# Attention in two passes over the heads, with the feed-forward of seven blocks beside the second pass

## The chip, the cores and the metric

The kernel runs on the 8 cores of one Trainium2 chip. Two cores share a sequence of the batch: each works out keys, values and the recurrent state of all 8192 positions and owns every second block of 256 rows, so 16 query blocks, numbered 0 to 15. No data passes between cores. The metric is the device time of the slowest core in microseconds, less being better.

## The reference, cut to what matters

```python
h = rmsnorm(x, norm1_g) * (1 + sc1) + sh1              # adaLN, sc1 and sh1 from c @ w_ada
q, k, v, xr, gr = split(h @ w_in)                      # 8 heads of 64
q, k = rmsnorm(q), rmsnorm(k)
attn = moba_attention(q, k, v)   # per query: its own block of 256 keys, causal, and the 3 best past blocks
lru  = rg_lru(causal_dwconv(xr)) * gelu(gr)            # a scan over the sequence
mix  = concat(rmsnorm(lru), rmsnorm(attn))             # attn is normalised over all 8 heads
x  = x + g1 * (mix @ w_out)
h2 = rmsnorm(x, norm2_g) * (1 + sc2) + sh2
gate, val = split(causal_dwconv(h2 @ w_up), 2)         # 2 x 2816 features, 3 taps
x  = x + g2 * ((silu(gate) * val) @ w_down)
```

Since the norm of `attn` runs over all heads, the feed-forward of a query block can start only when all 8 heads of that block are done.

## The kernel before, in words

The program is written out by hand for each engine, in three stages with a wait for everything between them.

**Stage 1** (to about 750 us) makes q, k, v, the chosen blocks and the recurrence, and writes them to DRAM (`KT_s`, `QT_s`, `NS_s`, `V_s`, `LR_s`, `H_s`, `G_s`). The change doesn't touch it.

**Stage 2** is the attention. The keys that a query did not choose get a large negative number by 32 extra rows of the product. The work is a list of *steps* `(h, i, j)`: head, query block, 512 keys. Block `i` has `i + 1` steps, and the row `i = -1` stands for the 32 halo queries (the two rows ahead of each block, needed by the three taps of the feed-forward's convolution); it has 2. All steps of one `(h, i)` are a *turn*. A step is `qk` on TensorE (four products of 256 columns into one of three PSUM tiles `SB`), one exponential on ScalarE of 128x1024 (L1290, into `PP`), and `pv` on TensorE (eight products of 65 columns into `OB`, L1264). TensorE issues `qk(n + 2)` ahead of `pv(n)`. At a turn's end VectorE divides and sums squares, and GpSimd sends the result to `AT_s`. There are 8 x 138 = 1104 steps. Beside them VectorE makes the modulation (16 pieces of `w_ada`), and casts or scales `w_out` (4 pieces), `w_up` (22) and `w_down` (11); every piece is 1 MB, staged in two tiles `STG`, and a piece is asked for when the one two before it has been used. At the start of each head the keys, queries and values of the head after next are loaded (2.8 MB).

**Stage 3** is the feed-forward, block by block (`q`), 22 *units* (`m`) a block. A unit is 16 products of 258 columns into two of the three tiles `PU` (L1580), the first tap on ScalarE (L1706), two more on VectorE (L1794, L1795), Silu on ScalarE, the product of the halves on GpSimd, and 4 products of 512 columns into `PY` (L1590), which hold the sums of the whole block. In between stand the next block's attention norm (`an_tiles`), output projection (`wo_tile`, L1555) and second norm (`row_norm`, `h3_tiles`, `h3_evac`), all through one PSUM bank `PW`.

## Time and profile before

| | us |
|---|---|
| median of the 3 runs (3028.02 to 3110.15) | 3028.26 |
| the profiled execution | 3022.78 |
| its span, slowest core (core 1) | 3021.2 |
| granted TensorE clock, mean of core 1 | 0.966 |
| TensorE busy | 2680.2 (89%) |
| ScalarE busy | 2270.6 (75%) |
| VectorE busy | 1701.0 (56%) |

The profiled execution lies 1.6 us above its own span and 5.5 us below the median. The profile's busy time of TensorE counts each product's whole way through the array, so that neighbours overlap: it is no measure of how near the engine is to its limit. For that the distance from one group of products to the next is read.

### The profile page before, as it was taken

To read this page: it belongs to the slowest core of one execution; us is meant where nothing else is said; L and a number is where in the kernel's file an instruction comes from. 1 tells how busy PE (TensorE), PEld (TensorE's weight loads), DVE (VectorE), ACT (ScalarE), POOL (GpSimd) and SP (SyncE) were. 2 spreads that over 40 slices of the span, in tenths; PEclk is the share of its full clock that TensorE was granted. 3 is DMA by queue.
4 is the path that set the end of the run, shared out by engine and by line. 5 is a ranking of instruction groups with operands and counts; after the bars stand their busy time and mean duration, and the time that the engine had idled before them with its cause. 6 is when DMAs were issued, how large, how long until landed. Compare 5 with 4: busy or idle time off the path is not lost. (4 is left out here: it accounts for less than half of the span.)

```text
span 3021.2 us, 76363 instructions; the slowest of 8 cores (3009.5 to 3021.2 us)
## 1 busy us (share of the span) xinstructions
PE 2680.2 (89%) x26151; PEld 1795.4 (59%) x26151; DVE 1701.0 (56%) x4124; ACT 2270.6 (75%) x3364; POOL 563.3 (19%) x702
## 2 busy tenths in 40 slices
PE   5778888885599999999999996999999999999998
PEld 2444454443366666666666663666666666666676
DVE  2788888886133333122111132777777777777776
ACT  1889999995499989999999995555555555555554
POOL 0222222221010001111000010222222222222222
PEclk8999999997699999999999997999999999999999
...
GB/s 280 128 88 119 111 109 116 121 92 54 144 86 95 58 106 123 103 145 80 48 11 48 37 95 107 40 50 50 50 50 60 65 60 50 50 50 51 42 16 29
DMA packets 170517, 243.10 MB, mean 80 GB/s; under 512 B 12320, under 2 KB 134816, under 8 KB 168800
## 3 DMA queue, kind: packets, MB, share of 16 engines
...
q10 hardware_dynamic: 2448, 0.94, 0.2%
...
## 5 line engine op out<-in xcount | busy, mean ns | idle before, releaser
L1290 ACT ACTIVATE PP<-SB 128x1024 bf16<-128x1024 f32 (+1 forms) x1104 | 1007.9, 1107 | 54.7 <-PE SB L1231 40.1
L1580 PE MATMUL PU<-HT,WUP 128*128 128x258 bf16 x5632 | 700.3, 274 | 33.9 <-DVE ACC L1795 30.5
L1706 ACT ACTIVATE ACC<-PU,FCB,FCW 128x256 f32<-128x256 f32 x704 | 392.2, 563 | 445.5 <-PE PU L1580 444.8
L1580 PEld LDWEIGHTS PU<-HT,WUP 128*128 128x128 bf16 x5632 | 544.9, 98 | 204.7 <-issue 53.0
L1231 PE MATMUL SB<-HEAD 96*128 96x256 bf16 x4096 | 639.7, 276 | 9.3 <-issue 7.3
L1264 PE MATMUL OB<-HEAD,PP 128*128 128x65 bf16 x8576 | 450.5, 194 | 36.3 <-issue 4.2
L1264 PEld LDWEIGHTS OB<-HEAD,PP 128*128 128x128 bf16 x8576 | 360.4, 98 | 198.9 <-issue 183.9
L1794 DVE SCALAR_TENSOR_TENSOR ACC<-PU,FCW,ACC 128x256 f32<-128x256 f32 x704 | 336.4, 478 | 170.7 <-ACT ACC L1706 169.6
L1912 POOL TENSOR_TENSOR ACTT<-ACC 128x256 bf16<-128x256 f32 x352 | 260.7, 741 | 830.9 <-ACT ACC L1710 830.6
L1317 DVE RECIPROCAL RD<-OB 128x2 f32<-128x2 f32 x128 | 21.7, 170 | 654.4 <-PE OB L1264 653.9
L1795 DVE SCALAR_TENSOR_TENSOR ACC<-PU,FCW,ACC 128x256 f32<-128x256 f32 x704 | 340.2, 483 | 76.0 <-DVE ACC L1794 3.2
L1231 PEld LDWEIGHTS SB<-HEAD 96*128 96x128 bf16 x4096 | 329.2, 98 | 37.5 <-issue 5.8
L1399 POOL DMA_DIRECT2D AT_s<-AO x128 | 108.9, 851 | 927.2 <-DVE AO L1319 907.4
L1590 PE MATMUL PY<-HEAD,ACTT 128*128 128x512 bf16 x1024 | 252.0, 378 | 0.0
L338 PE MATMUL RING<-HT,WIN 128*128 128x512 bf16 x1024 | 237.9, 383 | 0.3 <-DVE WIN L771 0.3
L338 PEld LDWEIGHTS RING<-HT,WIN 128*128 128x128 bf16 x1024 | 100.5, 99 | 118.6 <-issue 5.8
L1590 PEld LDWEIGHTS PY<-HEAD,ACTT 128*128 128x128 bf16 x1024 | 98.4, 97 | 80.5
L1710 ACT ACTIVATE ACC<-ACC 128x256 f32<-128x256 f32 x352 | 143.1, 407 | 0.2
L814 DVE SCALAR_TENSOR_TENSOR XRC<-XRC,CW 128x512 f32<-128x512 f32 x192 | 136.3, 776 | 0.4
L1555 PE MATMUL PW<-WOUT,MIX 128*128 128x512 bf16 x512 | 124.2, 386 | 1.9 <-DVE XD L1773 1.9
L346 PE MATMUL RING<-HT,WIN 128*128 128x256 bf16 x1024 | 124.9, 276 | 0.0
L352 PE MATMUL RING<-WIN,HT 128*128 128x512 bf16 x512 | 119.4, 388 | 0.0
...
## 6 DMA issues: line engine op xcount, KB each, us to landing
...
```

Of the source, the lines that this page charges most:

```text
L338: ins = e.matmul(b[:], lhsT=WIN[:, kc, lo + c * 128:lo + (c + 1) * 128], rhs=HT[p % 2][:, kc, :], start=kc == 0, stop=kc == 7)
L814: ins = e.scalar_tensor_tensor(out=XC[:, c, :], in0=XR[:, c, j:j + 512], scalar=CW[:, c, j:j + 1], in1=XC[:, c, :], op0=ALU.mult, op1=ALU.add)
L1231: ins = e.matmul(s[:, t * 256:(t + 1) * 256], lhsT=KX[hb][0:96, j * 512 + t * 128:j * 512 + (t + 1) * 128], rhs=QX[hb][0:96, qc], start=Tr ...
L1264: ins = e.matmul(ob[:, qh, 0:65], lhsT=PP[n % 4][:, col:col + 128], rhs=vx[:, j * 4 + kt, :], start=False, stop=own_late)
L1290: e.activation(out=PP[n % 4][:, 0:w], in_=SB[n % 3][:, 0:w], func=AF.Exp, scale=0.125).then_inc(p_ok, 1)
L1580: ins = e.matmul(PU[n % 3][:, 0:258], lhsT=WUP[:, kc, lo:lo + 128], rhs=HT3[q % 2][:, kc, :], start=kc == 0, stop=kc == 7)
L1590: ins = e.matmul(PY[t * 2 + nh][:], lhsT=ACTT[n % 8][:, t * 128:(t + 1) * 128], rhs=wdn(m)[:, nh * 512:(nh + 1) * 512], start=m == 0, stop ...
L1706: e.activation(out=ACC[k % 3][:, half, :], in_=PU[n % 3][:, 0:256], func=AF.Identity, scale=FCW[:, mm, 0:1], bias=FCB[:, mm:mm + 1]).then_ ...
L1710: e.activation(out=ACC[k % 3][:, 0, :], in_=ACC[k % 3][:, 0, :], func=AF.Silu).then_inc(si_ok, 1)
L1794: d.need(d.put(e.scalar_tensor_tensor(out=ACC[k % 3][:, half, :], in0=PU[n % 3][:, 1:257], scalar=FCW[:, mm, 1:2], in1=ACC[k % 3][:, half, ...
L1795: e.scalar_tensor_tensor(out=ACC[k % 3][:, half, :], in0=PU[n % 3][:, 2:258], scalar=FCW[:, mm, 2:3], in1=ACC[k % 3][:, half, :], op0=ALU. ...
L1912: e.tensor_tensor(out=ACTT[k % 8][:], in0=ACC[k % 3][:, 0, :], in1=ACC[k % 3][:, 1, :], op=ALU.mult).then_inc(at_ok, 1)
```

## The change

Stages 2 and 3 become one. The attention goes over the heads twice: the first pass (A) does the query blocks 0 to 7 and 16 halo queries of every head (296 steps), the second (B) the blocks 8 to 15 and the other 16 halo queries (808 steps). Everything that stood beside 1104 steps as preparation stands beside A: 31 pieces that VectorE uses (the modulation, `w_out` and `w_down`) and 22 of `w_up`, now cast by GpSimd (`up_weight`). The scaled `w_down` no longer stays in SBUF: it goes to DRAM (`WD_s`, 5.8 MB) and is read back in four groups for each of the first seven blocks (`down_rows`).

Pass B is dealt out over the units of the feed-forward: 30 steps (`LEAD`) over the 22 units `q = -1`, in which block 0 gets its projection and norms, and 778 over the 154 units of the blocks 0 to 6 (`part`, four portions a unit). The blocks 7 to 15 follow as before. In the shared units:

- `SB` has two tiles for scores instead of three, `PU` has two slots instead of three, and the attention's output has one bank instead of two, copied out by VectorE (`output_b`, `OC`) before the next turn's first `pv`.
- `w_down`'s product has no bank of its own: it is made in four groups of 5 or 6 units, four tiles of 512 columns each, through `PW`, and VectorE adds each tile to the residual (`down_tile`, `y_part`). That is 16 additions a block instead of 4.
- All three taps are VectorE's (`taps`). The gate's Silu is made of a tanh on ScalarE (`gate_tanh`) and one more operation of VectorE (`gate_sum`).
- Keys and values of a head come in four chunks of 2048 keys (`load_chunk`) while the last turn of the head before is under way.

The diff, cut to its core:

```diff
+        NA = 8
+        NF = 7
+        LEAD = 30
+        HQ = {-1: 0, 7: 1}
+        RING_A = 13
+        GROUPS = ((0, 6), (6, 11), (11, 17), (17, 22))
+        FIRST_PY = 22 * (NF - 1) + 17
+        UB = 44 * NF
...
+        PY = [SB[0][:, 0:512], SB[0][:, 512:1024], SB[1][:, 0:512], SB[1][:, 512:1024]]
+        PU = [SB[2][:, 0:512], SB[2][:, 512:1024], OBF[0][:]]
+        PW = OBF[1]
...
+        turns_a = [-1, 7, 0, 6, 1, 5, 2, 4, 3]
+        turns_b = [8, -2, 14, 9, 13, 10, 12, 11, 15]
+        steps = []
+        ends = {}
+        turn = {}
+        head_end = {}
+        for half, order2 in enumerate((turns_a, turns_b)):
             for h in range(8):
-                for i in turns:
+                for i in order2:
                     turn[(h, i)] = len(turn)
-                    for j in range(2 if i < 0 else i + 1):
+                    for j in range(1 if i < 0 else i + 1):
                         steps.append((h, i, j))
...
+        def sb_slot(n):
+            return n % 3 if n < n_a else (n - n_a) % 2
+
+        def pp_slot(n):
+            return n % 4 if n < n_a else (n - n_a) % 3
...
+        def part(q, m, s):
+            if q < 0:
+                return range(n_a + LEAD * (4 * m + s) // 88, n_a + LEAD * (4 * m + s + 1) // 88)
+            if q >= NF:
+                return range(0)
+            k = 4 * (22 * q + m) + s
+            rest = total - n_a - LEAD
+            return range(n_a + LEAD + rest * k // (88 * NF), n_a + LEAD + rest * (k + 1) // (88 * NF))
...
+        def pu_slot(n):
+            return n % 2 if n < UB else (n - UB) % 3
...
+        pieces = [("ada", g) for g in range(16)] + [("wo", g) for g in range(4)] + [("down", g) for g in range(11)]
+        places = [(h, i) for h in range(8) for i in turns_a if i >= 4]
+        piece_at = dict(zip(places, range(len(pieces))))
+        up_places = [(h, i) for h in range(8) for i in turns_a if i >= 5]
+        up_at = dict(zip(up_places, range(22)))
...
+                for h in range(8):
+                    for i in turns_a:
+                        if (h, i) in piece_at:
+                            w = piece_at[(h, i)]
+                            if pieces[w][0] == "down":
+                                keep_down(pieces[w][1])
+                            load_piece(w + 2)
+                        if (h, i) in up_at:
+                            load_up(up_at[(h, i)] + 2)
+                    if h + 2 < 8:
+                        load_half(h + 2)
+                    elif h == 6:
+                        e.wait_ge(pv_ok, head_end[(0, 6)])
+                        e.dma_start(out=KX[64:96, 4096:S], in_=oh[:, 4096:S]).then_inc(oh_in, 16)
+                        for c in range(4):
+                            load_chunk(0, c)
+                        for o in range(4):
+                            load_query(o)
...
+                        if q == -1 and m == 0:
+                            e.wait_ge(w_ok, len(pieces))
+                            e.wait_ge(wu_ok, 22)
+                            e.wait_ge(wd_out, 16 * 11)
+                            e.wait_ge(pv_ok, n_a)
+                            attn_done(e, 0)
+                            attn(0, 0)
+                            lru(0)
+                            halo_rows(0)
+                            rows(0)
+                            e.dma_start(out=FCW[:], in_=fcw).then_inc(fc_in, 16)
+                            e.dma_start(out=FCB[:], in_=fcb).then_inc(fc_in, 16)
+                            e.dma_start(out=ON3[:], in_=onesb).then_inc(fc_in, 16)
+                            down_rows(0, 0)
+                            down_rows(0, 1)
+                            mix_rows(NL, 0)
...
+                        if m == 5 and 1 <= q < NF:
+                            store(q - 1)
+                            rows(q + 1)
+                            down_rows(q, 1)
...
+                def step(n):
+                    if n + 2 < total:
+                        qk(n + 2)
+                    pv(n)
...
+                def down_tile(q, g, k):
+                    t, nh = k // 2, k % 2
+                    m0, m1 = GROUPS[g]
+                    if k == 0:
+                        e.wait_ge(at_ok, 22 * q + m1)
+                        e.wait_ge(wd_in[g % 2], 16 * (2 * q + g // 2 + 1))
+                    free_pw(("D", q, g, k))
+                    for m in range(m0, m1):
+                        ins = e.matmul(PW[:], lhsT=ACTT[(22 * q + m) % RING_A][:, t * 128:(t + 1) * 128], rhs=WDA[:, m % 11, nh * 512:(nh + 1) * 512], start=m == m0, stop=m == m1 - 1)
+                    ins.then_inc(pw_mm, 1)
...
+                for q in range(-1, NP):
+                    for m in range(22):
+                        mixed = 0 <= q < NF
+                        for n in part(q, m, 0):
+                            step(n)
+                        if q >= 0:
+                            up(q, m, 0)
+                        for n in part(q, m, 1):
+                            step(n)
+                        if q >= 0:
+                            up(q, m, 1)
+                        for n in part(q, m, 2):
+                            step(n)
+                        if 1 <= m <= 4 and 1 <= q < NF:
+                            down_tile(q - 1, 3, m - 1)
+                        if m == 5 and q + 1 < NP:
+                            an_tiles(q + 1)
+                        if m == 6 and q in HQ:
+                            halo_tiles(q, 0)
+                        if 7 <= m <= 10 and q + 1 < NP:
+                            wo_tile(q + 1, m - 7)
+                        if 11 <= m <= 12 and q in HQ:
+                            halo_wo(q, m - 11)
+                        if mixed and 11 <= m <= 13:
+                            down_tile(q, 0, m - 11)
+                        if m in (14, 16) and q + 1 < NP:
+                            h3_tiles(q + 1, (m - 14) // 2)
+                        if m == 17 and q in HQ:
+                            halo_tiles(q, 1)
+                        if mixed and 19 <= m <= 21:
+                            down_tile(q, 2, m - 19)
+                        for n in part(q, m, 3):
+                            step(n)
+                        if mixed and m == 13:
+                            down_tile(q, 0, 3)
+                        if mixed and 14 <= m <= 17:
+                            down_tile(q, 1, m - 14)
+                        if mixed and m == 21:
+                            down_tile(q, 2, 3)
+                        if m == 1 and 0 <= q - 1 < NP - NL:
+                            mix_sum(q - 1 + NL)
...
+                    if o > out_a:
+                        e.wait_ge(ao_ok, o)
+                    e.tensor_copy(OC[rows, 0:nq, :], OB[0][rows, 0:nq, :]).then_inc(oc_ok, 1)
+                    e.wait_ge(oc_ok, o - out_a + 1)
...
+                def taps(q, m, half):
+                    k = q * 22 + m
+                    n = 2 * k + half
+                    w = FCWH[:, m, :] if half else FCW[:, m, :]
+                    b = FCBH[:, m:m + 1] if half else FCB[:, m:m + 1]
+                    av = ACC[k % 3][:, half, :]
+                    pu = PU[pu_slot(n)]
+                    e.wait_ge(up_mm, n + 1)
+                    if k >= 3:
+                        e.wait_ge(at_ok, k - 2)
+                    d.need(d.put(e.tensor_scalar(out=av, in0=pu[:, 0:256], scalar1=w[:, 0:1], scalar2=b, op0=ALU.mult, op1=ALU.add)))
+                    d.need(d.put(e.scalar_tensor_tensor(out=av, in0=pu[:, 1:257], scalar=w[:, 1:2], in1=av, op0=ALU.mult, op1=ALU.add)))
+                    e.scalar_tensor_tensor(out=av, in0=pu[:, 2:258], scalar=w[:, 2:3], in1=av, op0=ALU.mult, op1=ALU.add).then_inc(cv_ok if half else cg_ok, 1)
...
+                def gate_sum(k):
+                    e.wait_ge(th_ok, k + 1)
+                    av = ACC[k % 3][:, 0, :]
+                    e.scalar_tensor_tensor(out=av, in0=TH[:], scalar=1.0, in1=av, op0=ALU.add, op1=ALU.mult).then_inc(gt_ok, 1)
```

TensorE in the attention before, from the start of a turn; `p_ok` counts exponentials:

```order
L1257 MATMUL OB1<-HEAD1,ZB 128x130 [waits p_ok,ao_ok,w_ok]
L1264 MATMUL OB1<-HEAD1,PP0 128x65 x8
L1231 MATMUL SB1<-HEAD1 128x256 [waits p_ok]
L1231 MATMUL SB1<-HEAD1 128x256 x3
L1264 MATMUL OB1<-HEAD1,PP1 128x65 [waits p_ok]
L1264 MATMUL OB1<-HEAD1,PP1 128x65 x6
L1231 MATMUL SB2<-HEAD1 128x256 [waits p_ok]
L1231 MATMUL SB2<-HEAD1 128x256 x3
```

TensorE in the shared units now; `cg_ok` and `cv_ok` count finished taps of the two halves:

```order
L1621 MATMUL OB0<-HEAD,PPQ 128x65 [waits p_ok]
L1621 MATMUL OB0<-HEAD,PPQ 128x65 x7
L1704 MATMUL SB2<-HTB,WUP 128x258 [waits cg_ok]
L1704 MATMUL SB2<-HTB,WUP 128x258 x7
L1580 MATMUL SB0<-PPQ,HEAD 128x256 [waits p_ok]
L1580 MATMUL SB0<-PPQ,HEAD 128x256 x3
L1621 MATMUL OB0<-HEAD,PPQ 128x65 [waits p_ok]
L1621 MATMUL OB0<-HEAD,PPQ 128x65 x7
L1704 MATMUL SB2<-HTB,WUP 128x258 [waits cv_ok]
L1704 MATMUL SB2<-HTB,WUP 128x258 x7
```

Between two steps there now stands half a unit of the feed-forward, into `SB2`, the tile that was the third one for scores.

VectorE in the feed-forward before, two units; `tap_ok` counts ScalarE's first taps:

```order
L1794 SCALAR_TENSOR_TENSOR ACC0<-PU0,FCW,ACC0 128x256 [waits tap_ok]
L1795 SCALAR_TENSOR_TENSOR ACC0<-PU0,FCW,ACC0 128x256 [waits p3_dve]
L1794 SCALAR_TENSOR_TENSOR ACC0<-PU1,FCW,ACC0 128x256 [waits tap_ok]
L1795 SCALAR_TENSOR_TENSOR ACC0<-PU1,FCW,ACC0 128x256 [waits p3_dve]
L1794 SCALAR_TENSOR_TENSOR ACC1<-PU2,FCW,ACC1 128x256 [waits tap_ok]
L1795 SCALAR_TENSOR_TENSOR ACC1<-PU2,FCW,ACC1 128x256 [waits p3_dve]
L1794 SCALAR_TENSOR_TENSOR ACC1<-PU0,FCW,ACC1 128x256 [waits tap_ok]
L1795 SCALAR_TENSOR_TENSOR ACC1<-PU0,FCW,ACC1 128x256 [waits p3_dve]
```

VectorE in the shared units now, one unit (`SB2` holds the up-projection, `FA` is `ACC`, `OB1` is `PW`):

```order
L2155 TENSOR_SCALAR FA<-SB2,FCW,FCB 128x256 [waits up_mm,at_ok]
L2156 SCALAR_TENSOR_TENSOR FA<-SB2,FCW,FA 128x256 [waits p1_dve]
L2157 SCALAR_TENSOR_TENSOR FA<-SB2,FCW,FA 128x256 [waits p1_dve]
L2162 SCALAR_TENSOR_TENSOR FA<-TH,FA 128x256 [waits th_ok]
L2155 TENSOR_SCALAR FA<-SB2,FCWH,FCBH 128x256 [waits up_mm,at_ok]
L2156 SCALAR_TENSOR_TENSOR FA<-SB2,FCWH,FA 128x256 [waits p1_dve]
L2157 SCALAR_TENSOR_TENSOR FA<-SB2,FCWH,FA 128x256 [waits p1_dve]
L2114 TENSOR_TENSOR XD0<-OB1,XD0 128x512 [waits pw_mm]
```

The first tap and the gate's sum came to VectorE, so a unit has seven operations where it had four.

The queue of SyncE before, at one of the early heads' ends:

```order
L1184 DMA WD2<-b_ada 128x256 [waits w_ok]
L1189 DMA STG1<-w_ada 128x8x256
L1171 DMA HEAD0<-KT_s 64x8192 [waits pv_ok]
L1172 DMA HEAD0<-QT_s 64x4128
L1173 DMA HEAD0<-NS_s 32x4128
L1174 DMA HEAD0<-V_s 128x64x64
L1184 DMA WD2<-b_ada 128x256 [waits w_ok]
L1189 DMA STG0<-w_ada 128x8x256
```

And in pass A, from a piece in the middle of a head to the first pieces of the next (`XD` and `GX` stage the modulation's pieces, `HTB` and `FA` those of `w_up`):

```order
L1365 DMA FA<-w_up 128x8x256 [waits wu_ok]
L1353 DMA GX<-b_ada 128x256 [waits w_ok]
L1354 DMA XD0<-w_ada 128x8x256
L1365 DMA HTB<-w_up 128x8x256 [waits wu_ok]
L1353 DMA GX<-b_ada 128x256 [waits w_ok]
L1354 DMA XD1<-w_ada 128x8x256
L1337 DMA HEAD<-KT_s 64x4096 [waits pv_ok]
L1338 DMA HEAD<-QT_s 64x2048
L1339 DMA HEAD<-QT_s 64x16
L1340 DMA HEAD<-NS_s 32x2048
L1341 DMA HEAD<-NS_s 32x16
L1342 DMA HEAD<-V_s 128x32x64
```

`w_up` came in between the pieces of `w_ada`, and a head's load is half as large, with a quarter as many steps between two of them (36 of blocks and one of the halo, before 136 and two).

## Rows read from the trace of the kernel before

**Rows 1.** The page: its head, and TensorE's line of section 1.
```profile
span 3021.2 us, 76363 instructions; the slowest of 8 cores (3009.5 to 3021.2 us)
PE 2680.2 (89%) x26151; PEld 1795.4 (59%) x26151; DVE 1701.0 (56%) x4124; ACT 2270.6 (75%) x3364; POOL 563.3 (19%) x702
```

**Rows 2.** Busy time by stage, core 1: stretch, its length, then each engine's busy time (instructions), TensorE's clock, DMA.
```profile
0.00:780.00 780.00, 596.23 (x3684) 331.48 (x3685) 561.42 (x1239) 615.91 (x960) 156.10 (x185) 0.94 0.41 124
1070.00:1360.00 290.00, 268.34 (x3903) 192.09 (x3899) 75.50 (x287) 273.10 (x300) 37.27 (x36) 0.96 0.45 117
1844.00:1895.00 51.00, 18.51 (x92) 8.09 (x93) 12.82 (x35) 8.41 (x17) 1.96 (x3) 0.62 0.30 91
2176.00:2457.00 281.00, 269.87 (x1986) 187.38 (x1985) 222.11 (x467) 161.56 (x326) 74.95 (x96) 1.00 0.16 52
```

**Rows 3.** Groups by shape in the attention stage: busy us, mean ns, idle before.
```profile
L1290 ACT ACTIVATE PP<-SB 128x1024 bf16<-128x1024 f32 x976 | 920.3, 1123 | 44.5 <-PE SB L1231 40.1 <-PE SB L1227 3.2 <-PE OB L1264 0.9
L1290 ACT ACTIVATE PP<-SB 128x896 bf16<-128x896 f32 x128 | 126.4, 987 | 10.3 <-PE SB L1238 9.0
L1253 PE MATMUL OB<-HEAD,PP 128*32 128x65 bf16 x512 | 21.0, 200 | 0.7 <-ACT PP L1290 0.6
L1227 PE MATMUL SB<-HEAD 96*128 96x32 bf16 x451 | 16.5, 176 | 0.0
```

**Rows 4.** TensorE's weight loads in order of time, two stretches of the attention stage.
```profile
1100.08 0.35 PEld L1231 LDWEIGHTS SB<-HEAD 96*128 96x128 bf16 x4
1100.74 0.35 PEld L1231 LDWEIGHTS SB<-HEAD 96*128 96x128 bf16 x4
...
1103.45 0.35 PEld L1231 LDWEIGHTS SB<-HEAD 96*128 96x128 bf16 x4
1104.11 0.31 PEld L1264 LDWEIGHTS OB<-HEAD,PP 128*128 128x128 bf16 x8 [0.32 <-issue]
1104.36 0.35 PEld L1231 LDWEIGHTS SB<-HEAD 96*128 96x128 bf16 x4
```

**Rows 5.** Groups by shape in the feed-forward stage.
```profile
L1795 DVE SCALAR_TENSOR_TENSOR ACC<-PU,FCW,ACC 128x256 f32<-128x256 f32 x704 | 340.2, 483 | 76.0 <-DVE ACC L1794 3.2
L1827 DVE TENSOR_SCALAR SSQ<-PW 128x256 f32<-128x256 f32 x13 | 5.4, 412 | 0.0
L1801 DVE TENSOR_TENSOR XD<-PY,XD 128x512 f32<-128x512 f32 x64 | 43.3, 680 | 2.3 <-PE PY L1590 2.3
L1785 DVE TENSOR_SCALAR HT<-PW,G,SH 128x256 bf16<-128x256 bf16 x120 | 40.7, 401 | 0.0
L1671 ACT ACT_TABLE_LOAD x15 | 19.2, 1283 | 2.0
```

**Rows 6.** In order of time: the first head's load issued, and ScalarE's first work on it.
```profile
754.29 0.52 SPq L1171 DMA_DIRECT2D HEAD<-KT_s  x1
...
780.12 1.28 ACT L1290 ACT_TABLE_LOAD   x1 [30.37 <-PE SB L1227]
```

**Rows 7.** The SyncE queue in 100 us with six weight pieces: packets, MB, share of 16 engines.
```profile
q1 hardware_dynamic: 8938, 8.91, 28.5%
```

**Rows 8.** Twenty us with one head's load under way, core 1.
```profile
1330.00:1340.00 10.00, 9.36 (x129) 6.11 (x126) 0.00 (x0) 10.00 (x12) 0.00 (x0) 1.00 1.05 251
1340.00:1350.00 10.00, 7.96 (x85) 6.28 (x86) 2.90 (x13) 6.65 (x8) 2.21 (x2) 0.69 1.04 145
```

**Rows 9.** TensorE in order of time, inside that load.
```profile
1344.12 0.40 PE L1264 MATMUL OB<-HEAD,PP 128*128 128x65 bf16 x4 [2.04 <-issue]
```

**Rows 10.** In order of time: last output of the attention stage, first product of the feed-forward.
```profile
1844.77 0.17 DVE L1317 RECIPROCAL RD<-OB 128x2 f32<-128x2 f32 x1 [3.50 <-PE OB L1264]
...
1855.71 0.88 DVE L1765 TENSOR_SCALAR HN<-AT,RSA 128x512 bf16<-128x512 f32 x2 [5.50 <-DMA AT<-AT_s]
...
1894.92 1.21 PEld L1580 LDWEIGHTS PU<-HT,WUP 128*128 128x128 bf16 x7 [1.97 <-issue]
```

1763 lines of the change are left out of this document (1009 added, 754 removed).

## The prediction

> **What bounds the kernel now.** I read the head of the page, then busy time by stage, then inside each stage the groups by shape and the order of time. The span is 3021.2 us, TensorE busy in 89% of it [rows 1]. By stage [rows 2]: TensorE looks equally full in the attention (268 of 290 us) and the feed-forward (270 of 281), but ScalarE is at 273 of 290 in the first and 162 of 281 in the second. Which engine sets the pace of the attention is told by distances. Where the exponentials are already there, one step's weight loads begin 0.66 us behind the last one's (one product short, so 0.67 for a full step); in the steady stretch they are 0.91 us apart, and TensorE's sequencer idles 0.32 us of it [rows 4]. ScalarE has one exponential of 0.94 us (920.3 / 976) for each step [rows 3]. So the attention is ScalarE's, with some 0.25 us of TensorE's time left over a step, 270 us in 1104 steps. The feed-forward is TensorE's: 1894.9 to 3021.2 [rows 10] is 1126 us, 70.4 us a block, 3.2 us a unit. Between them lie 50 us (1844.8 to 1894.9) in which both are nearly idle, and ahead of the attention ScalarE waits 30.4 us for the first head's load [rows 6]. The change is after those three: the leftover, the seam, the start.
>
> **The sum, part by part.** It is made against the profiled execution.
>
> *Start.* The first load is issued at about 754 and work begins at 780 [rows 6]. It carried 1 MB of constant rows and 2.8 MB of head, with the second head's 2.8 MB on its heels. Now it is 0.5 and 1.4 MB. A head's load runs with the DMA engines full: 3.96 MB in 20 us [rows 8]. Less the 1.05 MB of a weight piece at the rate below (3.4 us), that leaves 17 us a head, 174 GB/s; half a head 8.5 us. 2 MB at that rate is 12 us, and 2 us to land: first exponential at **769** (bounds: 766, and 780 as now).
>
> *Pass A: 296 steps.* ScalarE needs 288 x 0.92 = 265 us. The halo turn of a head is now 32 tiles: rows of 41 ns (21.0 / 512) and 37 ns (16.5 / 451) make 2.5 us, 21 us in all [rows 3]. VectorE makes a modulation sum in 8 dependent operations of 0.48 us (the same shape as in [rows 5]) with 0.11 us between (76.0 / 704), 4.7 us, and TensorE waits for it after 2 to 4 steps of a turn of 5 to 8; ScalarE has two exponentials in hand, which leaves me some 3.5 us for each of four heads, 14 us. Compute: 300 us. Against it the DMA queues: 53 pieces, 55.6 MB; the row of the weight pieces has 8.91 MB in 28.5 us of full engines, 313 GB/s [rows 7], so 178 us; eight half heads 68 us; the first head of pass B 14 us; `WD_s`, outputs and bias rows, 12.4 MB, 40 us. That is also 300 us, so the engines are full nearly throughout. What that does is seen under a head's load: TensorE stops for 2.04 us in the middle of a group, with nothing named that it waited for [rows 9], its clock is 0.69 in those 10 us, and ScalarE has 6.65 us busy of 10 [rows 8]. 3.35 us are lost in 20 us of full engines, a sixth. Over 300 us that is 50. I take **350 us** (300 + 50), so pass A ends at 1119. Lower bound 300, upper 430 (the loss twice, and 30 us of late pieces). I read the hole as the program's own instructions arriving late behind data. The Trainium skill (Runtime: NRT & Kernel Launch, Instruction fetch mechanics) has the fetch of the next block hidden behind the current one; by that rule these 50 us fall away and the sum is 50 lower. Rows 9 speak against it.
>
> GpSimd's 22 casts delay its output transfers by a few us; four `AO` tiles cover that. Its smaller descriptor memory can only delay the same transfers. Both at nothing; without the cover one cast would stand in each of 22 turns, an estimated 3 us each.
>
> *Seam.* Today 50.2 us, its chain being the output's landing, `AT`, projection, norms, halo. It stays, with two differences. `AT` is a single tile for 128 rows, and its second load is asked for behind 13 other transfers of some 5 MB, 16 us at 313 GB/s; the old chain waited 5.5 us for `AT` [rows 10] and then for its halo rows, so about half of the 16 is new. And 30 steps (28 us) stand in the queue between its links. I take **57 us**; bounds 50 (all steps hidden) and 78 (none). Blocks 0 to 6 start at 1176.
>
> *Shared units: 778 steps and 7 blocks.* TensorE: 778 x 0.67 = 521, 7 x 70.4 = 493, and the halo turns of 64 tiles, 5 us less one step each, 30 us: 1044. ScalarE: 778 x 0.92 = 716, 154 tanh at about 0.4, and some 12 us a block for the rest: 860. VectorE per unit: 6 taps (2 x 0.41 + 4 x 0.48) and the gate's 0.48 make 3.2, gaps 0.5; per block 16 + 4 additions of 0.68, 8 evacuations of 0.34 (40.7 / 120), norms and mixing about 12; and ten turns' outputs of five small operations (the reciprocal has 0.17 [rows 10]), 1.7 us each by my estimate: 127 us of a block's 158 [rows 5]. So TensorE is the longest and the other two fit. Then the frictions. One unit a block holds the second norm, with two table loads of 1.28 us; three others have VectorE at 7.2 to 7.7 us against 6.6 to 7.6 for TensorE: 22 us in all. At 72 turn ends the next turn's first `pv` waits for VectorE's copy: with the same portion holding the next step in one case of four, 0.2 us on average, 14 us. `PW` is asked for twice in six units of a block: 10 us. Seven heads' chunks bring holes as in rows 9, smaller loads being spread over 12 steps: 15 us. Together **1105 us**. Bounds: 1044, and 1250, which is each unit a microsecond later (8.1 us). Blocks 0 to 6 end at 2281.
>
> Queries, `down_rows` (5.8 MB a block), rows and stores come to some 14 MB a block, 95 GB/s, a third of full. A new block's rows wait for the store of the one two before; at 5 us each way they land a unit before use. At nothing; if late, the time is that of one transfer, 5 us a block.
>
> *Rest: 9 blocks* x 70.4 = 634, and 7 us for two more down products at the seam and the second halo: **641**. The end is at 2922.
>
> The profiled execution lies 1.6 above its span: 2924. The median stands 5.5 above it: **2930 us**, 98 less than 3028.26.
>
> **The rivals** are five.
>
> *Nothing waits.* Loads hidden in A, mixed units at TensorE's own sum: 769 + 300 + 50 + 1044 + 634 + 7 = 2797, **2803**. For it: the feed-forward alone keeps within 4% of its busy time. Against: rows 8 and 9.
>
> *The loads rule pass A* (the other side). 82 MB must move before pass B may start, for the seam waits for all pieces. At 313 GB/s they are hidden, but the row under a head's load shows 145 with full engines [rows 8], and here head loads and pieces always overlap. At 145 pass A takes 567 us, 217 more: **3147**. It decides from A longer than 448 us, 183 GB/s. Against: the other half of the same load has 251.
>
> *No overlap.* If the in-order streams wait for each other, the shared stage is the two works end to end: 716 + 493 + 30 = 1239, 134 more: **3064**. For it: two score tiles instead of three, so ScalarE can run only two steps ahead. Against: between two steps there is at most 1.7 us of other work, which two exponentials cover.
>
> *VectorE's queue at the turns.* Copy of the output behind both sets of taps: up to 3.6 us at each of 72 turns, 245 more, **3175**; it decides from 1.6 us a turn. Against: most turn ends have half a unit between them and the next `pv`.
>
> *TensorE's clock.* If eight cores at this density are granted less, 1044 / c grows. It decides from c = 0.87. The feed-forward alone, at 270 of 281 us busy on every core, has 1.00 [rows 2], full 2.4 GHz, and no shared unit is denser; the 1.2 GHz level shows where the engine had idled (0.62 in the seam). With 0.825, midway between the attention's 0.96 [rows 2] and the 0.69 of rows 8, the stage takes 1265, 160 more: **3090**. The Trainium skill (TensorE: Matmul & The Clock Gate, Part 1) tells of a limit of 13/16 once three cores of a die run dense products; by that rule this rival would hold in the feed-forward already, and the 1.00 speaks against it.
>
> **How the numbers follow.** Forecast 0.66, around 2930 (2850 to 2990 by its bounds); nothing waits 0.10; loads 0.07; no overlap 0.07; turns 0.05; clock 0.05. A measurement of this kernel tells some 2% from no change, so faster means below 2968, slower above 3089. Faster: nine tenths of the forecast and all of the first rival, 0.71. Slower: loads, turns and clock mostly, 0.13. Within: 0.16. The range of 8 in 10 takes in the forecast, the first rival's time and half-way forms of the others: 2790 to 3035.
>
> **What would show it.** First exponential near 769. A stage of some 350 us with the DMA share near 0.9, `issue` holes of TensorE and a clock under 1; then 57 us to the first L1704. A distance of some 7.2 us between units with TensorE over 90% busy, ScalarE near 75%, VectorE near 80%, clock 1.00. Blocks of 70.4 us after it. It is wrong if pass A is DMA's at under 200 GB/s, if waits on `oc_ok` or on `PW` come to more than 1 us each, or if the clock falls in the shared units.

## The result and the profile after

| | before | after |
|---|---|---|
| runs beside each other, median of the undisturbed ones, us | 3028.14 | 3166.98 |
| ratio, with its 95% interval | | 1.0457 (1.0414 to 1.0500) |
| profiled execution, us | 3022.78 | 3171.84 |
| its span, slowest core | 3021.2 | 3170.0 (core 0) |

The change makes the kernel 4.6% slower. I had forecast 2930 us, 3% faster, with a range up to 3035. Some executions of either kernel run disturbed on one die; all comparisons here leave them out.

The page of after, its head and section 1's first line (as [rows 1]):

```profile
span 3170.0 us, 79306 instructions; the slowest of 8 cores (3133.4 to 3170.0 us)
...
PE 2716.1 (86%) x26691; PEld 1913.1 (60%) x26691; DVE 2017.7 (64%) x4769; ACT 2162.3 (68%) x3068; POOL 594.6 (19%) x732
```

TensorE is busy for 36 us more than before, in a span that is 149 us longer. The stages on core 0, in windows with the columns of [rows 2]: pass A, its heads with pieces of `w_ada`, the seam, the shared units, block 7, blocks 8 to 15:

```profile
770.00:1184.00 414.00, 333.54 (x4133) 246.40 (x4133) 204.06 (x616) 276.16 (x296) 92.92 (x93) 0.78 0.78 194
820.00:1020.00 200.00, 164.67 (x1816) 121.81 (x1814) 98.78 (x317) 121.28 (x126) 39.99 (x40) 0.71 0.67 172
1184.00:1267.00 83.00, 54.78 (x610) 39.42 (x608) 16.30 (x57) 38.23 (x49) 2.92 (x5) 0.73 0.23 72
1267.00:2469.00 1202.00, 1099.10 (x13758) 868.26 (x13756) 746.65 (x1816) 869.82 (x1039) 175.53 (x234) 0.98 0.27 72
2476.00:2571.00 95.00, 80.49 (x539) 51.91 (x538) 60.28 (x130) 49.56 (x95) 18.74 (x25) 0.91 0.34 115
2571.00:3170.00 599.00, 543.76 (x3923) 371.13 (x3921) 423.22 (x897) 308.11 (x627) 147.11 (x190) 0.99 0.12 42
```

TensorE's clock was 0.96 and ScalarE nearly full (273 of 290 us) in the attention of before [rows 2]; here pass A has 0.78, and in its heads with `w_ada` 0.71 with ScalarE at 121 of 200 us. The DMA engines are not full there (0.67). The shared units have TensorE at 1099 of 1202 us and a clock of 0.98.

Against the forecast (medians over the eight cores of the profiled execution; the stages are parted by the first exponential, the last one of pass A, block 0's first product of the feed-forward, the last tanh and the end, and each length has a median of its own, so that they add up to 3159 where the median span is 3155):

| stage | forecast | bounds | measured | difference |
|---|---|---|---|---|
| start | 769 | 766 to 780 | 768 | 0 |
| pass A | 350 | 300 to 430 | 405 | 55 |
| seam | 57 | 50 to 78 | 85 | 28 |
| shared units | 1105 | 1044 to 1250 | 1201 | 96 |
| rest | 641 | none given | 700 | 59 |

**Pass A.** TensorE's waits there, core 0 (for whom: total, times, longest):

```profile
PE OB L1758 <- DVE GT L2032: 56.2, 16, 17.1
PE OB L1621 <- issue: 9.1, 5, 2.7
PE OB L1614 <- DVE AO L1992: 8.9, 3, 6.9
PE OB L1610 <- issue: 2.0, 1, 2.0
```

L1758 is the product that closes a modulation sum (`GT` is `ACCM`): 56 us in 16 waits, 48 to 61 on each of the eight cores. In the attention of before TensorE waited for such a sum once a core (the first, 8 to 11 us). The longest of the 16, 17.1 us here and 9 to 14 on the other cores, has another cause than the sum's length: the second piece of `w_ada`, loaded behind the second head, comes late. VectorE, at the start of that sum:

```profile
805.77 0.35 DVE L2029 TENSOR_SCALAR GT<-XD,CT 128x256 f32<-128x256 f32 x1 [13.69 <-DMA XD<-w_ada]
```

The holes with nothing named, as in [rows 9], are 12 us in all. What a wait for a sum does besides is seen in order of time; TensorE, around one of them:

```profile
878.10 0.60 PE L1580 MATMUL SB<-WDA 96*128 96x256 bf16 x4
...
878.79 0.38 PE L1580 MATMUL SB<-WDA 96*128 96x256 bf16 x2
...
883.01 1.19 PE L1758 MATMUL OB<-GT 128*128 128x256 f32 x2 [2.90 <-DVE GT L2032]
884.00 1.06 PE L1580 MATMUL SB<-WDA 96*128 96x256 bf16 x4
...
885.31 1.04 PE L1580 MATMUL SB<-WDA 96*128 96x256 bf16 x4
...
892.06 0.60 PE L1580 MATMUL SB<-WDA 96*128 96x256 bf16 x4
...
892.75 0.39 PE L1580 MATMUL SB<-WDA 96*128 96x256 bf16 x2
```

Ahead of the wait one step follows another after 0.69 us (878.10 to 878.79); behind it after 1.31 us (884.00 to 885.31), the same products at the lower of the two clocks, until some 9 us later (892.06 to 892.75 is 0.69 again). At 1.3 us a step TensorE is slower than ScalarE with its 0.92. So one wait of 2.9 us costs twice, and the next one (3.4 us, ended at 897.4) comes some 5 us after the clock is back. Behind the 16 waits of core 0 the granted clock is 0.5 for 3 to 10 us each time.

**Seam.** VectorE, the two halves of block 0's attention norm (as [rows 10]):

```profile
1193.52 0.49 DVE L2074 TENSOR_SCALAR HN<-AT,RSA 128x512 bf16<-128x512 f32 x1 [5.51 <-DMA AT<-AT_s]
...
1209.14 0.49 DVE L2074 TENSOR_SCALAR HN<-AT,RSA 128x512 bf16<-128x512 f32 x1 [12.82 <-DMA AT<-AT_s]
```

The second half waits 12.8 us for its load, issued at 1199.6 behind some 4 MB of others.

**Shared units.** TensorE's waits, core 0:

```profile
PE SB L1580 <- ACT PPQ L1827: 53.5, 98, 2.5
PE OB L1715 <- DVE HTB L2140: 19.5, 14, 2.8
PE OB L1715 <- DVE XD L2122: 7.7, 11, 2.3
PE SB L1577 <- DMA HEAD<-V_s: 6.4, 1, 6.4
PE OB L1614 <- DVE OC L2008: 5.7, 13, 1.5
PE SB L1580 <- DMA HEAD<-V_s: 3.5, 1, 3.5
PE OB L1746 <- DVE XD L2122: 2.3, 5, 0.7
```

These and the smaller ones are 101 us of 1201. `OC`, the turn's output that one of my rivals was built on, is 6.6. A diagonal step (`j == i`) in order of time, and the full one behind it:

```profile
1617.34 0.38 PE L1580 MATMUL SB<-PPQ,HEAD 96*128 96x256 bf16 x2
1617.65 0.28 PE L1584 MATMUL SB<-PPQ,HEAD 64*128 64x256 bf16 x1
1617.86 0.23 PE L1585 MATMUL SB<-TRI,IDB 128*128 128x128 bf16 x1
1618.03 0.23 PE L1586 MATMUL SB<-PPQ,HEAD 64*128 64x128 bf16 x1
1618.18 0.23 PE L1587 MATMUL SB<-TRI,IDB 128*128 128x128 bf16 x1
1618.25 0.41 PE L1621 MATMUL OB<-HEAD,PPQ 128*128 128x65 bf16 x8
1618.50 0.60 PE L1580 MATMUL SB<-PPQ,HEAD 96*128 96x256 bf16 x4
1618.94 0.41 PE L1621 MATMUL OB<-HEAD,PPQ 128*128 128x65 bf16 x8
1619.19 1.24 PE L1715 MATMUL OB<-WDA,FA 128*128 128x512 bf16 x5
```

The full step takes 0.69 us (1618.50 to 1619.19), the diagonal one 1.16 (1617.34 to 1618.50): five kinds of small products. TensorE's own time from such distances: 709 full steps 489, 62 diagonal 72, seven halo turns and the zero products 32, the blocks' up-projections 154 x 1.79 = 276, `w_down` 132, `w_out` 48, transposes and sums 12: 1061. With 101 of waits, 39 are left. I put them down to the lower clock behind the longer waits (0.98 over 1202 us is some 22 us by estimate) and to gaps too short to be listed.

**Rest.** TensorE in order of time in block 9, where block 10 gets its second norm, and then VectorE:

```profile
2695.63 1.05 PE L1704 MATMUL SB<-HTB,WUP 128*128 128x258 bf16 x8
2699.09 0.61 PE L1664 MATMUL OB<-IDB,HN 128*128 128x128 bf16 x8 [2.41 <-DVE HN L2132]
```

```profile
2693.73 0.74 DVE L2132 TENSOR_SCALAR HN<-XD,ST 128x1024 bf16<-128x1024 f32 x1
...
2696.37 2.47 DVE L2132 TENSOR_SCALAR HN<-XD,ST 128x1024 bf16<-128x1024 f32 x1
```

And GpSimd beside the second of these:

```profile
2695.95 2.35 POOL L2317 TENSOR_TENSOR MIX<-GT,SUM 128x1024 bf16<-128x1024 f32 x1
```

TensorE's transposes (L1664) wait 2.41 us for the second half of the row norm. That half takes 2.47 us where the first takes 0.74: it ends 0.5 us after GpSimd's operation of the mixing, which began before it. It did so in the kernel before too (2.48 us beside 2.35), where no one waited for it, since the transposes stood two units later. The diff has moved this chain: row norms at units 12 and 13 (before 9 and 10) with the first transposes at 14 (before 12). I had read the diff's `m` there and not asked what it does to the blocks that are not shared.

### The profile page after: what moved, and what is told of

Read it like the earlier page. It is cut to its first block, busy times and chain, and to the rows that moved or that the text cites. A ratio compares the mean times of both kernels' runs of the same rounds, so it can differ in the third digit from the quotient of the medians.

```text
span 3170.0 us, 79306 instructions; the slowest of 8 cores (3133.4 to 3170.0 us)
## 1 busy us (share of the span) xinstructions
PE 2716.1 (86%) x26691; PEld 1913.1 (60%) x26691; DVE 2017.7 (64%) x4769; ACT 2162.3 (68%) x3068; POOL 594.6 (19%) x732
## 4 chain that ended last, share of the span: by engine, by line
PE 55%; DVE 18%; issue 12%; ACT 8%; DMA 3%; SPq 2%; DVEq 1%; POOL 0%; ACTq 0%; POOLq 0%
PE SB L1704 13%; PE SB L1580 11%; PE OB L1621 6%; PE SB L1738 5%; PE OB L1715 4%; PE OB L1655 4%; ACT PPQ L1827 3%; PE OB L1704 3%; PE RING L340 2%; DVE GT L859 2%; PE RING L348 2%; DVE GT L2031 1%; DVE FA L2172 1%; DVE XRC L818 1%; DVE HT L783 1%
## 5 line engine op out<-in xcount | busy, mean ns | idle before, releaser
L1827 ACT ACTIVATE PPQ<-SB 128x1024 bf16<-128x1024 f32 (+2 forms) x1030 | 1009.4, 1010 | 408.8 <-PE SB L1580 312.9
L1704 PE MATMUL SB<-HTB,WUP 128*128 128x258 bf16 x4576 | 602.4, 276 | 21.6 <-DVE FA L2173 21.1
L1580 PE MATMUL SB<-PPQ,HEAD 96*128 96x256 bf16 x3072 | 478.9, 277 | 72.5 <-ACT PPQ L1827 67.4
L2332 POOL TENSOR_TENSOR FA<-FA 128x256 bf16<-128x256 f32 x352 | 259.6, 737 | 1267.3 <-DVE FA L2162 747.1
L1704 PEld LDWEIGHTS SB<-HTB,WUP 128*128 128x128 bf16 x4576 | 425.4, 98 | 114.2 <-issue 34.7
L1621 PE MATMUL OB<-HEAD,PPQ 128*128 128x65 bf16 x7172 | 385.9, 197 | 3.8 <-issue 3.2
L1580 PEld LDWEIGHTS SB<-PPQ,HEAD 96*128 96x128 bf16 x3072 | 278.3, 98 | 155.7 <-issue 93.4
L1621 PEld LDWEIGHTS OB<-HEAD,PPQ 128*128 128x128 bf16 x7172 | 350.0, 100 | 29.8 <-issue 7.0
L2172 DVE SCALAR_TENSOR_TENSOR FA<-SB,FCW,FA 128x256 f32<-128x256 f32 x264 | 126.4, 479 | 98.4 <-ACT FA L1908 97.6
L1715 PE MATMUL OB<-WDA,FA 128*128 128x512 bf16 x596 | 152.2, 391 | 27.8 <-DVE HTB L2140 19.5
L2173 DVE SCALAR_TENSOR_TENSOR FA<-SB,FCW,FA 128x256 f32<-128x256 f32 x264 | 127.7, 484 | 27.6
```

The source lines that it names most:

```text
L1580: ins = e.matmul(s[:, t * 256:(t + 1) * 256], lhsT=k[0:96, j * 512 + t * 128:j * 512 + (t + 1) * 128], rhs=qq[0:96, 0:256], start=True, st ...
L1621: ins = e.matmul(OB[ob][:, qh, 0:65], lhsT=pp[:, col:col + 128], rhs=vx[:, j * 4 + kt, :], start=False, stop=own_late)
L1704: ins = e.matmul(PU[pu_slot(n)][:, 0:258], lhsT=WUP[:, kc, lo:lo + 128], rhs=HT3[q % 2][:, kc, :], start=kc == 0, stop=kc == 7)
L1715: ins = e.matmul(PW[:], lhsT=ACTT[(22 * q + m) % RING_A][:, t * 128:(t + 1) * 128], rhs=WDA[:, m % 11, nh * 512:(nh + 1) * 512], start=m = ...
L1827: e.activation(out=PPA[pp_slot(n)][:, 0:w], in_=SB[sb_slot(n)][:, 0:w], func=AF.Exp, scale=0.125).then_inc(p_ok, 1)
L2332: e.tensor_tensor(out=ACTT[k % RING_A], in0=ACC[k % 3][:, 0, :], in1=ACC[k % 3][:, 1, :], op=ALU.mult).then_inc(at_ok, 1)
```

## The experiments

Each changes only what its diff says, on the kernel after. Stage times are medians over eight cores of the profiled execution, as in the table above (405, 85, 1201, 700); in the two runs without the tanh, the last exponential ends the shared units. Ratios are to the kernel before, on the same chip.

| run | pass A | seam | shared | rest | ratio (95%) |
|---|---|---|---|---|---|
| after | 405 | 85 | 1201 | 700 | 1.0457 (1.0414 to 1.0500) |
| late sums | 379 | 83 | 1199 | 703 | 1.0414 (1.0343 to 1.0485) |
| `w_up` loaded once | 393 | 84 | 1202 | 701 | 1.0440 (1.0410 to 1.0470) |
| rest's places | 403 | 84 | 1201 | 680 | 1.0374 (1.0319 to 1.0429) |
| LEAD 90 | 406 | 115 | 1163 | 702 | 1.0431 (1.0389 to 1.0473) |
| short sums | 359 | 83 | 1201 | 698 | 1.0333 (1.0305 to 1.0360) |
| split casts | 399 | 85 | 1200 | 701 | 1.0449 (1.0431 to 1.0468) |
| seams' order | 406 | 75 | 1202 | 695 | 1.0406 (1.0388 to 1.0425) |
| no tanh | 400 | 84 | 1190 | 699 | 1.0423 (1.0407 to 1.0440) |
| even steps | 401 | 82 | 1198 | 699 | 1.0422 (1.0405 to 1.0440) |
| all five | 366 | 72 | 1201 | 673 | 1.0187 (1.0167 to 1.0208) |
| all, steps end early | 365 | 74 | 1207 | 675 | 1.021, two runs |
| light pass A | 328 | 85 | 1204 | 701 | 1.0227 (1.0200 to 1.0254) |
| no logarithms | 399 | 85 | 1186 | 699 | 1.0396 (1.0367 to 1.0425) |
| no triangle products | 403 | 83 | 1186 | 701 | 1.040, two runs |
| light shared units | 398 | 82 | 1162 | 699 | 1.0318 (1.0293 to 1.0343) |

Stages that a run doesn't touch spread by 3 to 5 us, pass A by 8 (398 to 406), which is the error of one such number.

**Late sums.**

```diff
-                sum_at[ends[key] - (key[1] + 1) + (2 * key[1]) // 3] = w
+                sum_at[ends[key] - (1 if key[1] <= 5 else 2)] = w
```

> In pass A the product that closes a modulation sum stands after the turn's last step (turns of 5 and 6 steps) or last but one (7 and 8), instead of after 3 to 5 steps. Theory (sums): TensorE's waits for VectorE's sum, 2.5 us at each of 14 in 200 us, and the low clock that they bring (0.70) are what makes pass A 64 us longer than predicted; then the stretch with the w_ada pieces runs at a clock over 0.85, the waits fall below 1 us each, and pass A goes from some 414 to 350 to 370 us, the whole to 3105 to 3125. Rival (loads): the DMA engines and late instructions hold pass A; then the heads only wait for something else and the time changes by less than 15 us.

Pass A loses 25 us: right in kind, half of what I expected. In the 200 us from 820 the waits are 24.5 us in 10 (core 4), where after has 37.0 in 13 (core 6). VectorE itself is now late, and one reason shows in order of time, VectorE and then GpSimd (core 4):

```profile
900.40 0.22 DVE L1976 SCALAR_TENSOR_TENSOR JS<-AO 128x64 f32<-128x64 f32 x1 [0.18 <-DVE AO L1992]
...
901.69 1.81 DVE L1976 SCALAR_TENSOR_TENSOR JS<-AO 128x64 f32<-128x64 f32 x1 [0.17 <-DVE AO L1992]
```

```profile
901.51 1.90 POOL L2303 CAST WUP<-HTB 128x2048 bf16<-128x2048 f32 x1
```

The square of 128x64, 0.22 us just before, takes 1.81 and ends with the cast beside it. I had GpSimd's casts at nothing.

**Short sums** (six of the eight terms of every modulation sum are left out) and **split casts.**

```diff
-                    for kc in range(1, 7):
+                    for kc in range(1, 1):
```

> Each of the 16 modulation sums is made of its first and last term only, so VectorE has 2 operations where it has 8 (the modulation's values are not the true ones). Nothing else moves. Theory (sums): the six operations, 3.5 us each time, are what TensorE waits for in the first 250 us of pass A; then the waits at the closing product all but vanish, the clock there is over 0.9, and pass A takes 340 to 355 us instead of some 405: 50 to 65 us faster. Rival (loads, late instructions): the pieces of w_ada and w_up come at their own rate, so pass A stays over 385 us.

```diff
-                    e.tensor_copy(WUP[:, :, g * 256:(g + 1) * 256], USTG[g % 2]).then_inc(wu_ok, 1)
+                    for k in range(8):
+                        ins = e.tensor_copy(WUP[:, k:k + 1, g * 256:(g + 1) * 256], USTG[g % 2][:, k:k + 1, :])
+                    ins.then_inc(wu_ok, 1)
```

> Each of GpSimd's 22 casts of a w_up piece (1.90 us) is cut into 8 operations. In the trace a VectorE operation of 0.23 us that begins beside such a cast lasts until the cast's end (1.81 us). Theory (held operations): VectorE is held until GpSimd's operation ends, so with short operations the mean of its squares of 128x64 falls from 0.32 to under 0.26 us and pass A gains 5 to 20 us. Rival: it is the transfer of bytes that both share, then the mean stays over 0.30 us and the time within 5 us.

Short sums: 45 us off pass A, the time 1.2% off. Core 1 in the heads with `w_ada`, against the second line of the stages above:

```profile
820.00:1020.00 200.00, 169.90 (x2329) 125.91 (x2327) 87.79 (x319) 148.12 (x163) 51.30 (x53) 0.88 0.87 211
```

The clock is 0.88 instead of 0.71, ScalarE at 148 instead of 121 us. The waits at L1758 fall from 48 to 61 us a core to 7 to 25, and what is left of them is mostly the late second piece (14 to 18 us on the cores 0, 1, 4 and 6). So six of the eight operations of a sum, and TensorE waiting for them, are shown to be worth 45 us; I had 14 for all eight. It is a little less than the 50 to 65 expected, and the holes with nothing named grew from 9 to 14 us a core to 21 to 30. Split casts: VectorE's squares in pass A, first after with whole casts on core 4 of late sums, then with the split ones:

```profile
L1976 DVE SCALAR_TENSOR_TENSOR JS<-AO 128x64 f32<-128x64 f32 x128 | 41.5, 324 | 18.2 <-DVE AO L1992 11.2 <-DVE JS L1976 0.3
```

```profile
L1976 DVE SCALAR_TENSOR_TENSOR JS<-AO 128x64 f32<-128x64 f32 x128 | 30.9, 242 | 18.1 <-DVE AO L1992 11.2 <-DVE JS L1976 0.3
```

0.324 to 0.242 us a square (after itself has 0.31 to 0.32): VectorE's operation is held until GpSimd's ends. Pass A gains at most 6 us, within the spread. The Trainium skill (SBUF — State Buffer, SBUF: two separate sides) has these two engines share one pair of ports as an exclusive lock, held for a whole instruction. By that rule the square can't end before the cast, and the rows agree: 0.22 against 1.81 us.

**`w_up` loaded once, light pass A** (weights, and in the second the modulation too, are not the true ones).

```diff
                     if g >= 2:
-                        e.wait_ge(wu_ok, g - 1)
+                        return
```

> Only the first two of the 22 pieces of w_up are loaded; the other 20 casts read the same staged data again (so the feed-forward's weights are not the true ones; every operation is still made). 20 MB fewer in pass A, the sums as they were. Theory (sums): the first 250 us of pass A stay as they are, and only the stretch after 1060, where the DMA engines are full, gains: 15 to 35 us in all, 3135 to 3155. Rival (loads): pass A at a fixed rate loses a quarter of its bytes and 60 to 100 us, 3070 to 3110, and the stretch with the w_ada pieces gains its share.

> Pass A with all its side work light: sums of 2 operations, closing products late, casts in 8 parts, and w_up loaded for its first two pieces only (the modulation and the feed-forward's weights are not the true ones). What is left of pass A is its 296 steps, the halo turns, the other 31 pieces, the heads' loads and the outputs. With short sums alone pass A took 359 us, with 300 worked out for the steps and the turns. Theory (full DMA engines): the 59 us between are late pieces and late instructions while the engines are full, and 20 of some 75 MB fewer give back 20 to 35 us of them: pass A 325 to 340 us. Rival (TensorE's own work: the diagonal steps with five kinds of products, the halo turns, the half clock after each wait): pass A stays at 350 or more.

A quarter of the bytes alone is 12 us, hardly over the spread: the loads are not what pass A waits for first. With the sums short, pass A goes from 359 to 328 us when the sums stand late, the casts are split and these loads are left out, all three at once. These 32 us are within what was expected of the loads, but no run parts the three; the split casts had at most 6. Core 2 of the light one:

```profile
770.00:1090.00 320.00, 283.01 (x4067) 207.93 (x4066) 137.39 (x514) 264.18 (x291) 126.55 (x246) 0.93 0.75 180
```

ScalarE is at 264 of 320 us. 286 were worked out for the steps and halo turns; of the 42 left, 5 to 18 are one wait for the second piece of `w_ada`, which is loaded behind the second head's keys, and 7 to 13 are holes without a name.

**The seams' order.**

```diff
                             rows(0)
+                            attn(0, 1)
                             e.dma_start(out=FCW[:], in_=fcw).then_inc(fc_in, 16)
...
-                            if q == 0 or q >= NF:
+                            if q == 0 or q > NF:
                                 rows(q + 1)
...
+                        if q == NF and m == 3:
+                            rows(q + 1)
+                            evac(e, ("D", q - 1, 2, 3))
+                            down_rows(q, 0)
+                        if q == NF and m == 8:
                             e.dma_start(out=WDB[:, 0:9, :], in_=WD_s[11:20].rearrange("m p n -> p m n")).then_inc(wdb_in, 16)
```

> Only SyncE's order at the two seams: before block 0 the second load of the attention's output stands right behind the residual's rows, ahead of some 4 MB; at block 7 the outputs' and halo's rows go first, the next rows and the down weights three units later, the last 2.3 MB eight units later. Theory (queues): VectorE, and behind it TensorE, wait 12.8 us and 3 to 6 us for these loads; then block 0 starts 6 to 12 us earlier and block 7 takes 83 to 90 us instead of 98: 15 to 25 us in all, 3143 to 3155. Rival: the chain of links behind the load sets the seams, then less than 6 us.

10 us off the seam, 5 off the rest (block 7: 94 to 88 us). The wait for the second load is 3.6 us now. What is left of the seam I read as the chain itself, with 30 steps between its links.

**LEAD 90.**

```diff
-        LEAD = 30
+        LEAD = 90
```

> LEAD is 90 instead of 30: 60 more steps of pass B stand in the 22 units before block 0, and 718 instead of 778 in the shared units. Theory: the seam has 84 us with ScalarE idle for more than half of them, so that 60 steps cost there at most 20 us, and each step less in the shared units gives back its 0.69 us of TensorE and more, 45 us: 25 to 45 us faster, 3125 to 3147. Rival (queue): steps stand between the links of the seam's chain in the in-order queues, so the seam grows by the steps' own 55 us and the time stays within 15 us.

60 steps move out of the shared units, which give back 38 us (0.63 a step), and the seam grows by 30 (0.50 a step). The time stays within 15 us, as the rival had it, but the seam grows by half of the steps' own 55 us: between the theory's 20 at most and the rival's 55. Steps in an in-order queue delay the links of a chain though ScalarE is idle for half of that stage.

**The rest's places.**

```diff
+        def u_an(q):
+            return 4 if q > NF else 5
+
+        def u_h3(q):
+            return (15, 18) if q > NF else (14, 16)
...
-                        if m in (14, 16) and q + 1 < NP:
-                            h3_tiles(q + 1, (m - 14) // 2)
+                        if m in u_h3(q) and q + 1 < NP:
+                            h3_tiles(q + 1, u_h3(q).index(m))
```

> In the blocks 8 to 15 alone, the next block's chain is spread: its attention norm, projection and row norm stand one unit earlier, and the two groups of transposes and their evacuations at units 15 and 18 instead of 14 and 16. Theory (crowding): a block of the rest takes 75.5 us instead of 70.4 because VectorE has the row norms, the evacuations and the mixing on each other's heels in units 12 to 17, and TensorE waits 2.4 us for the row norm and some 4 us for taps; then blocks 8 to 14 take 71 to 73 us, 18 to 30 us less in all, 3140 to 3152. Rival: the third slot of the up-projection in another bank, or the lower share of the DMA queues, makes them long; then the blocks stay at 75 us and the time within 5 us.

Blocks 8 to 14 take 72.8 us instead of 75.7 (the same blocks took 70.1 before the change), the rest 20 less: within the expected range. TensorE's waits in two such blocks of core 4:

```profile
PE SB L1710 <- DVE FA L2179: 4.9, 7, 2.3
PE OB L1710 <- DVE FA L2179: 4.4, 5, 2.3
PE OB L1647 <- DVE HN L2080: 0.9, 2, 0.4
```

The wait for the row norm (4.8 us in two blocks of after) is gone. Both halves of the norm take 0.74 us now in these blocks (core 0), since GpSimd's operation of the mixing no longer runs beside them; how much of the 20 us is this and how much the greater distance to the transposes, the run doesn't part.

**No tanh, even steps.** The first leaves out the gate's tanh in blocks 0 to 6.

```diff
-            k = 4 * (22 * q + m) + s
+            cut = (0, 2, 11, 16, 20)
+            u = 20 * (22 * q + m)
+            end = 20 * (22 * NF - 0)
             rest = total - n_a - LEAD
-            return range(n_a + LEAD + rest * k // (88 * NF), n_a + LEAD + rest * (k + 1) // (88 * NF))
+            return range(n_a + LEAD + rest * min(u + cut[s], end) // end, n_a + LEAD + rest * min(u + cut[s + 1], end) // end)
```

> In the shared units ScalarE makes no tanh and VectorE's gate sum reads a constant (so silu is left out of blocks 0 to 6; 154 operations of 0.41 us less on ScalarE, nothing else moves). Theory (two score tiles): TensorE waits 53 us for exponentials in the shared units because other work of ScalarE stands between two of them and only two can be in hand; without the tanh half of these waits and of what the clock loses behind them go, 20 to 45 us. Rival (TensorE itself): its own work sets the shared units and the waits would turn up elsewhere, under 10 us.

> The 778 steps of pass B are dealt out evenly in TensorE's time: a unit's two half up-projections have 45% of its 5 steps between them (2 or 3) and the other 55% behind them (2 or 3), where it was a quarter (1 or 2) and three quarters (3 or 4 in a row). The order within a unit is else the same. Theory (bunches): four steps in a row cost ScalarE 3.7 us and TensorE 2.8, which is where TensorE waits 53 us for exponentials, and a wait also lowers the clock of what follows; then these waits fall below 25 us and the shared units from 1201 us to 1150 to 1175: 25 to 50 us faster. Rival (ScalarE's other work, or TensorE itself): the waits stay over 40 us, and the time changes by less than 15 us.

11 and 3 us, the second within the spread. My two theories of the waits for exponentials (too little in hand, bunches of four steps) fall: of after's 53 us, 43 and 48 stay (core 0). They are small and many. Counted by unit, after has 16 us of them in the seven units 12, with the norm and its two table loads.

**No logarithms, no triangle products, light shared units** (norms, mask and silu changed or left out).

```diff
-                    n = a.put(e.activation(out=ST3[:, 2:4], in_=ST3[:, 0:2], func=AF.Ln, scale=1.0 / D, bias=EPS))
+                    n = a.put(e.activation(out=ST3[:, 2:4], in_=ST3[:, 0:2], func=AF.Copy, scale=1.0 / D))
...
-                            e.matmul(s[:, 512:640], lhsT=IDB[:], rhs=TRI[:], start=False, stop=True)
```

> The logarithms of the second norm and of the mixing's sum are plain copies in every block (so these norms are not the reference's), and with them two table loads of 1.28 us a block are gone. Theory (table loads): TensorE waits 16.2 us of its 58 for exponentials in the seven units 12, where the norm and the loads stand in ScalarE's queue; then the shared units take 12 to 20 us less, 1181 to 1189. Rival: the norm's squares of 1.05 us hold them; then less than 6 us.

> In pass B the 62 diagonal steps make no products with the triangle (so the causal mask inside a block is left out): 2 small products of 0.16 and 0.07 us less each. Theory (TensorE's own work sets the shared units): 0.23 us off each of 60 steps is 14 us, and the stage follows in full: 1185 to 1191. Rival (waits set it): ScalarE, which has 0.92 us for that step, takes the gain back, less than 5 us.

> No tanh, no logarithms, no triangle products and evenly dealt steps together (silu, norms and mask are left out or changed). Theory (TensorE's own work, with waits that add up one by one): 11 + 16 + 14 + 3 us, the shared units near 1157, and TensorE's waits for exponentials under 20 us. Rival (waits that feed each other): more than the sum, 1130 or less.

16, 15 and 40 us, where 16, 14 and 44 had been expected. What is left of the waits for exponentials, core 3, without logarithms and with all of it light:

```profile
PE SB L1580 <- ACT PPQ L1827: 41.2, 92, 1.4
```

```profile
PE SB L1582 <- ACT PPQ L1831: 33.0, 79, 1.4
```

The gains add up one by one (16, 15, 11 and 3 make 45, measured 40), so the waits hardly feed each other, and TensorE's own products count in full. The theory's other half missed: 33 us of waits for exponentials are left where under 20 were expected.

**All five together** (late sums, split casts, both seams, even steps, the rest's places; the whole reference is computed), and with the steps ending three units earlier.

> The later closing products in pass A, the split casts, both seams' orders, the even steps and the spread chain of blocks 8 to 15, together; all of the reference is computed. If they add up: 25 + 6 + 16 + 20 and what the even steps bring (25 to 50) from 3169: 3050 to 3080, still 1 to 2% slower than the kernel before. If the even steps bring nothing: about 3100.

> As the one with all five, and the steps end three units before block 7 starts (778 steps in 151 units, not 154). Theory (second seam): block 7 takes 90 us, 20 more than its neighbours, because its first units wait for the last turn's output, its landing and its load in the middle of the down weights; three units earlier hide the chain's first part: 5 to 15 us faster than all five. Rival: the units that carry more steps (5.15 instead of 5.05) lose what block 7 wins: within 5 us.

3081.6 to 3093.1 us, 2.5% less than after and 1.9% more than before. It is about what the parts add up to with nothing from the even steps (3100 expected in that case). Ending the steps early wins nothing (3095 and 3097): the fuller units lose 6 us, and block 7 takes 87.9 us as it did without it (87.8), the rest 675 for 673. So block 7 isn't held by the last turn's output, which is there three units earlier. No version beats the kernel before.

## Why the prediction was wrong

*Start*: right (768 for 769).

*Pass A*: the step that failed is the term of the modulation sums, 14 us for "four heads". I counted 3.5 us once a head; every turn with a piece of `w_ada` has the wait, 16 in all, and each is followed by 3 to 10 us of TensorE at its lower clock: 45 us by short sums. My other term was too large: the holes with nothing named, 50 us by scaling [rows 9], are 9 to 14 us a core in after and 21 to 30 in short sums. The 405 us are 286 for steps and halo turns, 45 for the sums, 32 that go with late sums, split casts and 20 MB fewer together, and 42 left even then, among them the late second piece. Late pieces stood only in my upper bound, and VectorE held by the casts was priced at nothing. The DMA engines are not full for nearly all of the pass, as I had it: their share is 0.78, and 0.67 in the heads with `w_ada`. [rows 8] are 20 us of a head's load, and I spread their loss over a pass with other limits. I also took 0.92 us for an exponential that [rows 3] have at 0.94, 6 us here.

*Seam*: 85 for 57, over its bound. The queue behind `AT` was foreseen at half of 16 us and is worth 10; the steps between the links, 28 us of ScalarE that I took as hidden, show by half (0.50 us each in LEAD 90, so some 15 for the 30, an estimate). With today's 50 that makes 75; 10 us stay open.

*Shared units*: the mechanism was right (TensorE sets them, clock 0.98, VectorE and ScalarE fit), its size not. Steps and halo turns are 593 where I had 551, since 62 diagonal steps take 1.16 us (30 more) and the full ones 0.69, and I priced all at 0.67; the blocks' products are 468 where I had 493, because 70.4 us a block, I take it, holds the waits of the kernel before. The frictions, 61, are 140: waits 101, low clock and short gaps 39. Of these the table loads were rightly named (16 by the run without them), the outputs' copy was overpriced (14, measured 6.6), and the waits for `PW` and its evacuations underpriced (10, measured 29.5).

*Rest*: 634 + 7 for 700. Block 7, whose extra work I gave 7 us, takes 94 us where block 8 takes 77. SyncE's order is worth 6 of the 17; for the others no run shows the cause. On core 0 TensorE waits 14.5 us in block 7 and 6.5 in block 8, has a clock of 0.91 and 0.98, and makes 536 and 500 products. The blocks 8 to 14 take 75.7 us instead of 70.1, 39 us in all, of which the norm's places alone take back 20; the other half stays open. "The blocks 7 to 15 follow as before" was my reading of the diff, and wrong.

*Rivals.* Nothing waits: refuted by all three stages behind the start. Loads: pass A stayed below its 448 us. Turns: 6.6 us, nothing. Clock in the shared units: nothing, but I had looked for it in the wrong stage. No overlap: its total of 1239 us for the shared units is nearer than my 1105, but not its reason, since the in-order streams hold TensorE for only 101 us. The chance of faster was added up wrongly: nine tenths of 0.66 and 0.10 make 0.69, not 0.71.

*Where the gain went.* At the old 0.965 us a step (1064.7 us from 780.1 to 1844.8, in 1104 steps) the work of the shared units took 778 x 0.965 + 7 x 70.4 = 1244 us; now 1201. That is all that the sharing wins, 43 us, and 11 at the start. Against it pass A has 119 us more than its 296 steps took before, the rest 66, the seam 6 beyond its 30 steps: 119 + 66 + 6 - 43 - 11 is 137 us more, 139 by the medians of the cores' spans (3155.4 and 3016). What the leftover of 0.25 us a step could give (194 us in 778 steps) went for the most part into 140 us of waits and gaps.
